# Row factors folded into ScalarE's copies and exponentials, and one rotation of the shared key

## The edit

The low rank vectors are transposed and projected without their row factors, and ScalarE's copies of the projected queries, keys and values multiply by them instead. The query heads are no longer multiplied by their norm's factor; it goes, times the softmax scale, into the scale operand of the exponentials and into the bias. Keys are still multiplied, in two parts. The shared key is squared once (its sum is added to each head's) and rotated once; one product per position tile then spreads it to all heads with their factors.

```diff
--- before
+++ after
                 def q_out(tt):
...
+                    act.wait_ge(lora_ready, upto(l, lora_ready, 1))
...
-                                       ACT.Copy).then_inc(q_sbuf, 1)
+                                       ACT.Copy, scale=norm[:, 7, 2 + tt:3 + tt]).then_inc(q_sbuf, 1)
...
                 def kv_out(tt):
...
+                        act.activation(qk[:, tt, HEADS + 4 * i:HEADS + 4 * i + 4, 0:NOPE], src[:, :, 0:NOPE], ACT.Copy,
+                                       scale=norm[:, 7, 4 + tt:5 + tt]).then_inc(kv_sbuf, 1)
+                        act.activation(vtok[:, tt, 4 * i:4 * i + 4, :], src[:, :, NOPE:], ACT.Copy,
+                                       scale=norm[:, 7, 4 + tt:5 + tt]).then_inc(kv_sbuf, 1)
...
                 def qk_square():
                     act.wait_ge(kv_sbuf, upto(l, kv_sbuf, 8))
-                    act.wait_ge(key_shared, upto(l, key_shared, TT))
                     act.wait_ge(q_sbuf, upto(l, q_sbuf, 4))
                     for tt in range(TT):
-                        act.activation(sq[:, tt, :, :], qk[:, tt, :, :], ACT.Square, scale=QKD ** -0.5).then_inc(qk_squares, 1)
+                        act.activation(sq[:, tt, 0:HEADS, :], qk[:, tt, 0:HEADS, :], ACT.Square, scale=QKD ** -0.5).then_inc(qk_squares, 1)
+                        act.activation(sq[:, tt, HEADS:, 0:NOPE], qk[:, tt, HEADS:, 0:NOPE], ACT.Square, scale=QKD ** -0.5).then_inc(qk_squares, 1)
+                        act.activation(sq[:, tt, HEADS, NOPE:], qkv[:, tt, QR + KVR:U0], ACT.Square, scale=QKD ** -0.5,
+                                       accum_out=norm[:, 1, 24 + tt:25 + tt]).then_inc(qk_squares, 1)
...
                 def exps(c):
...
-                        ... ACT.Exp, scale=SCALE,
+                        ... ACT.Exp,
+                                       scale=norm[:, 3, q0 + hh:q0 + hh + 1], bias=norm[:, 2, lo + 12 + hh:lo + 13 + hh],
...
                 def lora_scale():
                     dve.wait_ge(lora_squares, upto(l, lora_squares, 2 * TT))
                     rsqrt(done, norm[:, 7, 2:6], norm[:, 2, 0:4])
-                    for tt in range(TT):
-                        TS(lora[:, tt, 0:QR], qkv[:, tt, 0:QR], norm[:, 7, 2 + tt:3 + tt], None, ALU.mult).then_inc(lora_ready, 1)
-                        TS(lora[:, tt, QR:QR + KVR], qkv[:, tt, QR:QR + KVR], norm[:, 7, 4 + tt:5 + tt], None, ALU.mult).then_inc(lora_ready, 1)
+                    dve.engine_nop().then_inc(lora_ready, 1)
-                def shared_key():
-                    dve.wait_ge(qkv_sbuf, upto(l, qkv_sbuf, 2 * TT))
-                    dve.wait_ge(u_sbuf, upto(l, u_sbuf, CH_T))
-                    for tt in range(TT):
-                        dve.tensor_copy(qk[:, tt, HEADS:, NOPE:], bc(qkv[:, tt, QR + KVR:U0], 1, HEADS)).then_inc(key_shared, 1)
                 def qk_norm():
                     for tt in range(TT):
-                        dve.wait_ge(qk_squares, upto(l, qk_squares, tt + 1))
-                        dve.tensor_reduce(norm[:, 2, tt * 16:tt * 16 + 16], sq[:, tt, :, :], AXX, ALU.add).then_inc(dve_chain, done.add())
+                        dve.wait_ge(qk_squares, upto(l, qk_squares, 3 * tt + 3))
+                        dve.tensor_reduce(sums(tt, 0), sq[:, tt, 0:HEADS, :], AXX, ALU.add).then_inc(dve_chain, done.add())
+                        dve.tensor_reduce(sums(tt, 1), sq[:, tt, HEADS:, 0:NOPE], AXX, ALU.add).then_inc(dve_chain, done.add())
+                    dve.wait_ge(dve_chain, done.n)
+                    for tt in range(TT):
+                        TS(sums(tt, 1), sums(tt, 1), norm[:, 1, 24 + tt:25 + tt], None, ALU.add).then_inc(dve_chain, done.add())
                     dve.wait_ge(dve_chain, done.n)
                     W = TT * 2 * HEADS
                     rsqrt(done, norm[:, 3, 0:W], norm[:, 2, 0:W])
-                    for tt in range(TT):
-                        TTN(qk[:, tt, :, :], qk[:, tt, :, :], bc(norm[:, 3, tt * 16:tt * 16 + 16], 2, QKD), ALU.mult).then_inc(dve_chain, done.add())
+                    of_queries = norm[:, 3, 0:W].rearrange("p (t n) -> p t n", t=TT)[:, :, 0:HEADS]
+                    TS(of_queries, of_queries, SCALE, None, ALU.mult).then_inc(dve_chain, done.add())
...
                         for i in range(2):
-                            TTN(sq[:, i, :, 0:ROPE].rearrange("p (w h) d -> p w h d", w=2), qk[:, tt, :, NOPE:].rearrange("p (w h) d -> p w h d", w=2),
-                                bc(turn_gain[:, i, tt, :, :], 2, HEADS), ALU.mult).then_inc(dve_chain, done.add())
+                            TTN(sq[:, i, 0:HEADS, 0:ROPE], queries, bc(turn_gain[:, i, tt, 0, :], 1, HEADS), ALU.mult).then_inc(dve_chain, done.add())
+                            TTN(sq[:, i, HEADS, 0:ROPE], key, turn_gain[:, i, tt, 1, :], ALU.mult).then_inc(dve_chain, done.add())
+                        of_keys = norm[:, 3, tt * 16 + HEADS:tt * 16 + 2 * HEADS]
+                        TTN(qk[:, tt, HEADS:, 0:NOPE], qk[:, tt, HEADS:, 0:NOPE], bc(of_keys, 2, NOPE), ALU.mult).then_inc(dve_chain, done.add())
                         dve.wait_ge(dve_chain, done.n)
...
                         TTN(half[:, :, 0, :], ca[:, :, 0, :], sa[:, :, 1, :], ALU.subtract).then_inc(dve_chain, done.add())
                         TTN(half[:, :, 1, :], ca[:, :, 1, :], sa[:, :, 0, :], ALU.add).then_inc(dve_chain, done.add())
+                        ck, sk = (sq[:, i, HEADS, 0:ROPE].rearrange("p (i f) -> p i f", i=2) for i in range(2))
+                        turned_key = sq[:, 0, HEADS + 1, 0:ROPE]
+                        TTN(turned_key[:, 0:HALF], ck[:, 0, :], sk[:, 1, :], ALU.subtract).then_inc(dve_chain, done.add())
+                        TTN(turned_key[:, HALF:], ck[:, 1, :], sk[:, 0, :], ALU.add).then_inc(dve_chain, done.add())
+                        dve.wait_ge(dve_chain, done.n)
+                        TTN(qk[:, tt, HEADS:, NOPE:], bc(turned_key, 1, HEADS), bc(of_keys, 2, ROPE), ALU.mult).then_inc(dve_chain, done.add())
...
                 def row_max(c):
...
-                        TS(norm[:, 2, lo + 12 + 2 * b:lo + 14 + 2 * b], norm[:, 2, lo + 2 * b:lo + 2 * b + 2], -SCALE, None,
-                           ALU.mult).then_inc(row_max_ready, 1)
+                        STT(out=norm[:, 2, lo + 12 + 2 * b:lo + 14 + 2 * b], in0=norm[:, 2, lo + 2 * b:lo + 2 * b + 2], scalar=-1.0,
+                            in1=norm[:, 3, q0:q0 + 2], op0=ALU.mult, op1=ALU.mult).then_inc(row_max_ready, 1)
...
                 def lora_turn():            (on PE)
-                    pe.wait_ge(lora_ready, upto(l, lora_ready, 2 * TT))
...
-                            src = lora[:, tt, c:QR:QC] if c < QC else lora[:, tt, QR + c - QC:QR + KVR:KVC]
+                            src = qkv[:, tt, c:QR:QC] if c < QC else qkv[:, tt, QR + c - QC:QR + KVR:KVC]
```

More of the change, by code:

```diff
@@ L203, in build @@
         lora_squares = of_layer("lora_squares", 4)
-        lora_ready = of_layer("lora_ready", 4)
+        lora_ready = of_layer("lora_ready", 1)
         loraT_psum = of_layer("loraT_psum", 5)
@@ L210, in build @@
         kv_sbuf = of_layer("kv_sbuf", 8)
-        qk_squares = of_layer("qk_squares", 2)
+        qk_squares = of_layer("qk_squares", 6)
         qk_ready = of_layer("qk_ready", 1)
@@ L225, in build @@
         ssm_c_sbuf = of_layer("ssm_c_sbuf", 3)
-        key_shared = of_layer("key_shared", 2)
         table_ready = of_layer("table_ready", 32)
@@ L830, in kv_out @@
                         src = bank(UP_BANKS[tt] + i).rearrange("p (h d) -> p h d", h=4)
-                        act.activation(qk[:, tt, HEADS + 4 * i:HEADS + 4 * i + 4, 0:NOPE], src[:, :, 0:NOPE], ACT.Copy).then_inc(kv_sbuf, 1)
-                        act.activation(vtok[:, tt, 4 * i:4 * i + 4, :], src[:, :, NOPE:], ACT.Copy).then_inc(kv_sbuf, 1)
+                        act.activation(qk[:, tt, HEADS + 4 * i:HEADS + 4 * i + 4, 0:NOPE], src[:, :, 0:NOPE], ACT.Copy,
+                                       scale=norm[:, 7, 4 + tt:5 + tt]).then_inc(kv_sbuf, 1)
+                        act.activation(vtok[:, tt, 4 * i:4 * i + 4, :], src[:, :, NOPE:], ACT.Copy,
+                                       scale=norm[:, 7, 4 + tt:5 + tt]).then_inc(kv_sbuf, 1)
                 def qk_square():
                     act.wait_ge(kv_sbuf, upto(l, kv_sbuf, 8))
-                    act.wait_ge(key_shared, upto(l, key_shared, TT))
                     act.wait_ge(q_sbuf, upto(l, q_sbuf, 4))
                     for tt in range(TT):
-                        act.activation(sq[:, tt, :, :], qk[:, tt, :, :], ACT.Square, scale=QKD ** -0.5).then_inc(qk_squares, 1)
+                        act.activation(sq[:, tt, 0:HEADS, :], qk[:, tt, 0:HEADS, :], ACT.Square, scale=QKD ** -0.5).then_inc(qk_squares, 1)
+                        act.activation(sq[:, tt, HEADS:, 0:NOPE], qk[:, tt, HEADS:, 0:NOPE], ACT.Square, scale=QKD ** -0.5).then_inc(qk_squares, 1)
```

(46 more changed lines are left out.)

## What the kernel has to compute

```
def rmsnorm(x, g):
    xf = x.astype(jnp.float32)
    y = xf * lax.rsqrt(jnp.mean(xf * xf, axis=-1, keepdims=True) + EPS)
    return (y * g.astype(jnp.float32)).astype(x.dtype)
...
    q = (rmsnorm(q_c, q_lora_g) @ w_uq).reshape(bsz, seq, MLA_HEADS, QK_HEAD_DIM)
    kv = (rmsnorm(kv_c, kv_lora_g) @ w_ukv).reshape(bsz, seq, MLA_HEADS, QK_NOPE_DIM + V_HEAD_DIM)
    k_nope, v = kv[..., :QK_NOPE_DIM], kv[..., QK_NOPE_DIM:]
    k_pe = jnp.broadcast_to(k_r[:, :, None, :], (bsz, seq, MLA_HEADS, QK_ROPE_DIM))
    k = jnp.concatenate([k_nope, k_pe], axis=-1)
    q = rmsnorm(q, q_head_g)
    k = rmsnorm(k, k_head_g)
    q = jnp.concatenate([q[..., :QK_NOPE_DIM], apply_rope(q[..., QK_NOPE_DIM:], cos, sin)], axis=-1)
    k = jnp.concatenate([k[..., :QK_NOPE_DIM], apply_rope(k[..., QK_NOPE_DIM:], cos, sin)], axis=-1)
...
    s = einsum(q, k) * scale          # block-causal mask, softmax, times v
```

## Where the time went without the edit

| what | value |
|---|---|
| device time, median of 3 runs | 887.25 us (887.14 to 887.89) |
| device time of the profiled execution | 888.97 us |
| its span in the profile | 887.2 us |
| PE busy | 773.6 us (87%) |
| VectorE (DVE) busy | 400.1 us (45%) |
| ScalarE (ACT) busy | 188.8 us (21%) |
| chain that ended last | PE 44%, DMA 24%, DVE 24%, issue 4%, ACT 2% |

### One profiled run, no edit

One profiled execution on the slowest core, in us unless ns is written; L12 is line 12 of the kernel. 1 busy time (PEld: TensorE's weight loads), 2 busy tenths in 40 slices (PEclk: granted clock), 3 DMA queues, 4 the chain that ended last, 5 costly groups with the idle time before them and its releaser, 6 DMA issues.

```text
span 887.2 us, 10179 instructions
## 1 busy us (share of the span) xinstructions
PE 773.6 (87%) x4008; PEld 379.5 (43%) x4008; DVE 400.1 (45%) x903; ACT 188.8 (21%) x465; POOL 41.6 (5%) x94
## 2 busy tenths in 40 slices
PE   6997979999989997577799999999998899777757
PEld 5553444544545443133265444445445444333312
DVE  5999999522242111011069999991315211111101
ACT  4132225311221111000130342443014111110101
POOL 4400000500000000000040000000000000000000
PEclk9999999999999999889899999999999999999888
DMA  9544112297599999999962442224795999999994
GB/s 340 237 190 190 30 71 90 95 382 313 252 367 429 428 426 423 429 428 425 422 285 96 189 190 95 95 96 182 301 420 223 385 426 426 424 428 428 428 423 198
DMA packets 26628, 259.64 MB, mean 293 GB/s; under 512 B 3280, under 2 KB 3536, under 8 KB 7120
## 3 DMA queue, kind: packets, MB, share of 16 engines
q1 hardware_dynamic: 26288, 258.85, 71.2%
q10 hardware_dynamic: 288, 0.08, 0.1%
HBM read 257.87 MB, written 1.05 MB: 292 GB/s over the span
## 4 chain that ended last, share of the span: by engine, by line
PE 44%; DMA 24%; DVE 24%; issue 4%; ACT 2%; SPq 1%; POOL 0%; DVEq 0%; POOLq 0%
DMA arena<-in_w_gate_up 16%; PE psum L1644 8%; DMA ssm_w<-in_w_down 8%; PE psum L2057 7%; PE psum L1978 6%; PE psum L2043 4%; DVE arena L1301 3%; PE psum L2073 3%; PE psum L1862 3%; PE psum L2082 2%; DVE arena L1320 2%; DVE arena L1312 2%; PE psum L1679 2%; DVE arena L1313 2%; PE psum L1810 2%
## 5 line engine op out<-in xcount | busy, mean ns | idle before, releaser
L1810 PE MATMUL psum<-ringA,hT 128*128 128x512 f32 x256 | 113.1, 594 | 0.6 <-issue 0.6
L2057 PE MATMUL psum<-ringA,arena 128*32 128x512 f32 x640 | 82.7, 657 | 29.9 <-DMA ringA<-in_w_gate_up 25.1
L1559 DVE SCALAR_TENSOR_TENSOR arena<-arena,psum 128x256 f32<-128x256 f32 x16 | 6.7, 421 | 185.3 <-ACT arena L1017 185.3
L1644 PE MATMUL psum<-ringA,arena 128*128 128x512 f32 (+1 forms) x176 | 72.5, 567 | 2.8 <-ACT arena L882 1.4
L1810 PEld LDWEIGHTS psum<-ringA,hT 128*128 128x128 f32 x256 | 47.6, 191 | 57.1 <-issue 57.1
L2043 PEld LDWEIGHTS psum<-arena 128*128 128x128 f32 x512 | 59.9, 195 | 21.1 <-issue 21.1
L2043 PE MATMUL psum<-arena 128*128 128x128 f32 x512 | 63.0, 282 | 5.3 <-issue 4.0
L2057 PE MATMUL psum<-arena 128*32 128x512 f32 x384 | 46.6, 614 | 23.7 <-DMA arena<-in_w_gate_up 20.6
L2057 PEld LDWEIGHTS psum<-ringA,arena 128*32 128x32 f32 x640 | 22.1, 116 | 88.3 <-issue 64.5
L1978 PE MATMUL psum<-ringA,hT 128*128 128x512 f32 x128 | 57.2, 597 | 1.7 <-ACT hT L970 1.2
L1571 DVE COPY arena<-psum 128x512 f32<-128x512 f32 x16 | 11.1, 691 | 93.8 <-PEq L2137 74.7
(11 more groups left out here) (243 smaller groups left out, 985.1 us busy)
## 6 DMA issues: line engine op xcount, KB each, us to landing
ringA<-in_w_gate_up SPq DMA_DIRECT2D x40, 2048.0 KB, 21.9
arena<-in_w_gate_up SPq DMA_DIRECT2D x24, 2048.0 KB, 21.4
ringA<-in_w_mixing SPq DMA_DIRECT2D x42, 1024.0 KB, 7.3
ringB<-in_w_down SPq DMA_DIRECT2D x10, 2048.0 KB, 19.8
arena<-in_w_down SPq DMA_DIRECT2D x6, 2048.0 KB, 24.3
ssm_w<-in_w_down SPq DMA_DIRECT2D x6, 1024.0 KB, 28.7
hT<-in_w_down SPq DMA_DIRECT2D x6, 1024.0 KB, 26.8
x<-in_w_down SPq DMA_DIRECT2D x4, 1024.0 KB, 18.5
```

The source lines that it names most:

```text
L1644: last = mm(dst, lhs(c), rhs(c), start=c == 0, stop=c == n - 1, **kw)
L1810: last = mm(bank(4 + g % 2), hT[:, c, tt * P:(tt + 1) * P], w[:, c, :], start=c == 0, stop=c == KC - 1)
L2057: last = mm(psum[e * SLOT:(e + 1) * SLOT, par, :], gathered[:, n, e * SLOT:(e + 1) * SLOT], half[:, e, :, c, :], start=n == 0, stop=n == K ...
```

## Measured

Change in run time: -0.8%.

The changed kernel took 880.46 us (median of 7 runs, 879.83 to 883.26), the kernel before beside it 887.44 us: a ratio of 0.992 (95% interval 0.9897 to 0.9944), so 7.0 us less, between 5.0 and 9.1. The profiled execution of the changed kernel was the longest of the seven, 883.26 us, with a span of 881.5 us. Single executions scatter by some us in the expert stages, so where the time went is read from marks in the mixing stages.

A forecast was written before the change was run, and what follows sets the result against it. VectorE's state-space tiles were taken as the bound where the change acts, with PE nearly as full in layer 2. 3.2 us in layer 1 plus 1.5 in layer 2, about 4.7, less a little, 4.4: 882.9 us, range 880.9 to 885.6.

The forecast's parts named there:

- VectorE's state-space tiles bound layer 1 and all of the saving passes there: Layer 1, 23 to 160 us: VectorE busy 132.78 of 137 us, so all 3.2 us saved is on the path.
- 3.2 us in layer 1, 1.1 of it in the head norm: VectorE's queue, per layer: 2.10 us saved ahead of the head norm and about 1.1 in it.
- in layer 2 the low rank saving falls where PE's chain rules and is lost: Layer 2 before 507 us: PE's chain rules, so the 1.53 us of low rank products brings nothing.
- PE's fullness takes a little of the rest in layer 2, 1.5 us left of 1.7: Layer 2, 507 to 592 us: PE, busy 80.64 of 85 us, may reduce the other 1.7 us saved to 1.5.
- ScalarE's longer squares don't matter: Head norm: ScalarE's longer squares end well before VectorE needs them; old ones start at 90.8 us, sums at 103.4.
- the gain passes through the expert stages: After the mixing stage: PE's chain and the weight stream, which starts behind this stage, should let the gain through.
- The feared way to slower: Both layers: a longer PE hole before its large matmuls dips the granted clock, giving 889.5 us; chance of slower 0.03.

The follow-up runs named there:

- second comparison: The unmodified changed kernel run once more against the kernel before, on the same chip as the kernel with 16 dead products per layer: 880.97 us, ratio 0.9928.

## Looking back

### Why the prediction was right in direction and too small

**The main cause.** The change is faster because it takes time out of VectorE's queue, and that queue sets when the mixing stage ends. In layer 1 the queue is 1.28 us (low rank products), 0.41 us (key copies) and 2.03 us (head norm) shorter, 3.72 in all, and the gate matmuls behind it start 3.70 us earlier. In layer 2 the last two, 2.44 us, are on the path, and the stretch from the skip connection to those matmuls fell from 85.94 to 83.48 us. That makes 3.70 and 2.46, 6.2 us, for the measured 7.0 us (5.0 to 9.1); a second comparison measured 5.7 us, and its trace has 3.43 and 2.41 in the same two places. Putting the four low rank products back on VectorE as unread work, with PE still released early, moved layer 1's gate matmuls back by 1.40 us, from 156.70 to 158.10; so the gain of that part is VectorE's time and not PE's earlier release. Adding 16 products of 128x32 that nobody reads to VectorE's head norm in each layer (1.64 us there) moved those matmuls back by 1.63 us, made layer 2's stretch 1.6 to 1.7 us longer and the whole kernel 3.5 us slower, 884.49 against 880.97 us.

**Forecast: VectorE's state-space tiles bound layer 1 and all of the saving passes there.** Right. PE's idle time took the shift, its wait for the turned heads (2.90 us before, 0.83 after) above all: PE was busy 123.2 us before and 123.4 us after in a stretch that is 4 us shorter.

**Forecast: 3.2 us in layer 1, 1.1 of it in the head norm.** This is the step that failed first; with 1.5 us for layer 2 it led to a forecast of 4.4 us in all. The head norm gave 2.03 us, not 1.1. Every term had been priced at the mean duration that the profile gives for a group of instructions. Between instructions with no wait for one another VectorE starts the next some 70 to 90 ns before the record of the last one ends, so a product of 128x32 shows 183 ns and costs the queue 0.10 us; 16 of them added as unread work cost 1.64 us per layer and not 2.9 (16 times 183 ns). The change swaps few long instructions for many short ones. So the new short ones were overpriced: the turn of queries and key is 0.96 us per position tile (0.42, 0.10, 0.33, 0.10 and issue) where 1.2 was taken, and the turns with the sums and differences of halves fell from 4.27 to 3.31 us per layer, by 0.96 where 0.19 was forecast; the sums of squares with their new additions and the scaling came to 0.16 us more where 0.4 was forecast. The products with the factors went from 3.43 us to 2.22, a saving of 1.21 where 1.29 was forecast. The same error ran the other way on what was removed: the low rank products, forecast at 1.53 us, were 1.28, and the key copies, at 0.57, were 0.41. Net 3.7 against 3.2. The Trainium skill, "Perfetto Trace Analysis", section "Optimizing Scalar/DVE Operations", puts the data-access overhead of a VectorE instruction on SBUF at some 60 ns and says that the profiled latency is about twice that, as the half in which the write is acknowledged overlaps with the next instruction. The trace agrees that a fixed part overlaps, and shows it somewhat larger: 83 of the 183 ns here, 70 to 90 ns in the other forms.

**Forecast: in layer 2 the low rank saving falls where PE's chain rules and is lost.** Right, but by a small margin. With the low rank part alone, layer 2 took 57.17 us from its projections (449.73) to the skip connection (506.90), the same as before (450.00 to 507.17). VectorE waited for PE at that point 0.60 us before the change and 0.97 us after it (3.98 in the second trace), and in the two kernels that kept the low rank products beside the shorter head norm VectorE itself was on the chain there.

**Forecast: PE's fullness takes a little of the rest in layer 2, 1.5 us left of 1.7.** Wrong, and the second term that failed: it took nothing, and 2.46 us came through of the 2.44 that had been taken out. The fear had the right mechanism and the wrong depth. With the rotation left out as well, another 3.31 us off the head norm, layer 2's stretch shortened by 1.65 us only, and VectorE was found waiting for PE's scores (0.77, 0.58 and 0.80 us); layer 1 still passed 3.30 us.

**Forecast: ScalarE's longer squares don't matter.** Right: they end by 92.5 us in layer 1 and the sums start at 101.78.

**Forecast: the gain passes through the expert stages.** Borne out by the times of whole kernels (7.0 and 5.7 us less, where the two stretches give 6.2 and 5.8), but not by single marks, which scatter by more than the step. From the gate matmuls of layer 1 to the skip connection of layer 2 eight traces have 345.3 to 349.7 us, and from layer 2's first output projection to the end 239.9 to 244.8, in no order that follows what the kernels do. That the first trace of the changed kernel still had 3.90 us in hand at layer 2's skip connection is luck: the second one had 0.50. The 0.8 us by which the measured 7.0 exceeds 6.2 lies inside its interval, and its cause stays open.

**The feared way to slower** (a dip of the granted clock in front of PE's large matmuls) did not cost: the clock was 0.52 from 88 to 91 us and 0.91 from 91 to 94 us after the change, where it had been 0.65 and 0.78, with the whole stretch hidden behind VectorE. The dip also differs between traces of one kernel (0.64 and 0.50 in the second trace of the changed kernel), while the gate matmuls came within 0.3 us of each other.

### What to carry to other kernels

Price an instruction in a full queue by the spacing of starts in the chain or the timeline and not by the mean duration of its group, above all when few long instructions are traded for many short ones that don't wait for each other: the mean counts a tail of some 80 ns that the next one overlaps. Work that the bounding engine need not do is worth its spacing only in stretches where that engine is on the chain; the other half of the check is how much idle time the next engine has left, and here layer 2 passed on all of the 2.44 us that the change took out, but of 5.75 us, with the rotation left out too, only 4.11 (85.94 to 81.83).

### What was not expected of the hardware

A VectorE instruction of one form has two prices in these traces. A product of 128x32 behind a wait for its forerunner costs 0.22 us from start to start (in the inverse root, 0.20 and 0.02 of issue); one with no such wait costs 0.10, and four of them 0.41. Of two equal 128x256 products the first, which stands behind a wait, takes 0.42 us of the chain and the next 0.33. So at 128x32 the wait more than doubles the price, and at 128x256 it adds about a third.
